# Stick-breaking attention by differences of value rows instead of explicit weights

**Trace summary.** One profiled execution on the slowest core, in us unless ns is written; L12 is line 12 of the kernel. 1 busy time (PEld: TensorE's weight loads), 2 busy tenths in 40 slices (PEclk: granted clock), 3 DMA queues, 4 the chain that ended last, 5 costly groups with the idle time before them and its releaser, 6 DMA issues.

```text
span 470.7 us, 7414 instructions
## 1 busy us (share of the span) xinstructions
PE 403.4 (86%) x2662; PEld 306.5 (65%) x2662; DVE 291.1 (62%) x393; ACT 255.8 (54%) x355; POOL 119.7 (25%) x176
## 2 busy tenths in 40 slices
PE   4999999999979799799998634999999999978700
PEld 3887788888857477578886523777777777746400
DVE  3526633445470799933301275799999999968654
ACT  4656231444532879621347740788788878666300
POOL 0475100341420000001327633122222223200731
PEclk9999999999998999999999955999999999999965
DMA  7965202222341400016932587799999999999558
GB/s 240 271 179 183 95 11 82 89 91 91 134 135 50 141 2 1 2 46 226 415 119 81 162 357 221 243 351 377 284 327 317 284 308 347 308 313 339 185 187 306
DMA packets 39908, 92.95 MB, mean 197 GB/s; under 512 B 12080, under 2 KB 12080, under 8 KB 39872
## 3 DMA queue, kind: packets, MB, share of 16 engines
q1 hardware_dynamic: 30800, 69.87, 44.5%
q0 software_dynamic: 5088, 16.06, 10.5%
q10 hardware_dynamic: 3984, 6.56, 3.8%
HBM read 81.27 MB, written 13.04 MB: 200 GB/s over the span
## 4 chain that ended last, share of the span: by engine, by line
PE 42%; DMA 16%; DVE 8%; ACT 8%; issue 5%; POOL 3%; SPq 1%; ACTq 1%; POOLq 0%; DVEq 0%
PE bank L1490 12%; PE bank L1492 11%; PE bank L1491 11%; DMA raw<-in_w_up_dram 5%; DMA raw<-in_w_down_dram 5%; DVE left L1110 2%; ACT xn L918 2%; PE bank L1813 2%; DMA normed_tokens<-xn 2%; DMA raw<-expert_rows,early_y 2%; DMA xs<-normed_tokens,idx_cur 1%; POOL rstd L506 1%; DVE stick L1112 1%; DMA expert_rows<-yout 1%; PE bank L1517 1%
## 5 line engine op out<-in xcount | busy, mean ns | idle before, releaser
L1362 DVE TENSOR_TENSOR wlo<-raw,whi 128x2048 fp32r<-128x2048 f32 x47 | 107.4, 2286 | 13.1 <-ACT whi L951 13.0
L1490 PE MATMUL bank<-whi,xT_hi 128*128 128x512 f32 x224 | 93.6, 418 | 2.3 <-DVE wlo L1049 2.3
L951 ACT ACTIVATE whi<-raw 128x2048 fp32r<-128x2048 f32 x45 | 86.1, 1913 | 11.0 <-DMA raw<-in_w_up_dram 6.4
L1491 PE MATMUL bank<-wlo,xT_hi 128*128 128x512 f32 x224 | 89.1, 398 | 0.0
L1492 PE MATMUL bank<-whi,xT_lo 128*128 128x512 f32 x224 | 89.1, 398 | 0.0
L1490 PE MATMUL bank<-whi,xsT_hi 128*96 128x512 f32 x128 | 52.4, 409 | 3.6 <-DVE xsT_lo L1368 3.4
L1490 PEld LDWEIGHTS bank<-whi,xT_hi 128*128 128x128 f32 x224 | 43.0, 192 | 12.8 <-issue 4.6
L1492 PE MATMUL bank<-whi,xsT_lo 128*96 128x512 f32 x128 | 51.1, 399 | 0.0
L1491 PE MATMUL bank<-wlo,xsT_hi 128*96 128x512 f32 x128 | 50.9, 398 | 0.0
L1492 PEld LDWEIGHTS bank<-whi,xT_lo 128*128 128x128 f32 x224 | 43.0, 192 | 9.7
L1491 PEld LDWEIGHTS bank<-wlo,xT_hi 128*128 128x128 f32 x224 | 43.2, 193 | 7.7
(11 more groups left out here) (210 smaller groups left out, 670.6 us busy)
## 6 DMA issues: line engine op xcount, KB each, us to landing
raw<-in_w_gate_dram SPq DMA_DIRECT2D x32, 512.0 KB, 5.3
raw<-in_w_up_dram SPq DMA_DIRECT2D x32, 512.0 KB, 7.8
raw<-in_w_down_dram SPq DMA_DIRECT2D x32, 512.0 KB, 5.7
raw<-in_w_in_dram SPq DMA_DIRECT2D x9, 1024.0 KB, 5.4
expert_rows<-yout POOLq DMA_DIRECT2D x16, 384.0 KB
raw<-in_w_out_dram SPq DMA_DIRECT2D x4, 1024.0 KB, 5.1
x_sb<-in_x_prompt_dram SPq DMA_DIRECT2D x8, 256.0 KB, 6.2
normed_tokens<-xn ACTq DMA_DIRECT2D x4, 512.0 KB, 5.0
```

Of the source, the lines that this page charges most:

```text
L951: act.activation(whi[SPLIT_OF[m3]][:, :], eraw[slot][:, :], ACT.Copy).then_inc(m_hi, 1)
L1362: dve.tensor_tensor(wlo[SPLIT_OF[m3]][:, :], eraw[slot][:, :], whi[SPLIT_OF[m3]][:, :].bitcast(F32), ALU.subtract).then_inc(m_lo, 1)
L1490: pe.matmul(acc, x_hi, w_hi, start=start, stop=False)
L1491: pe.matmul(acc, x_hi, w_lo, start=False, stop=False)
```

**Timings so far.**

- runs: 472.25, 472.42, 465.75 us
- profiled execution: 472.51 us, span 470.7 us
- TensorE (PE) busy: 403.4 us, 86%
- VectorE (DVE) busy: 291.1 us, 62%
- ScalarE (ACT) busy: 255.8 us, 54%
- GpSimd (POOL) busy: 119.7 us, 25%
- mean granted clock of TensorE: 0.947
- attention stage: about 152 to 203 us of the span

**Task.**

```python
def stick_breaking(q, k, v, q_pos, k_pos):
    z = jnp.einsum('bqhd,bshd->bhqs', q, k).astype(jnp.float32) * (SB_HEAD_DIM ** -0.5)
    causal = k_pos[None, :] < q_pos[:, None]
    log_beta = jax.nn.log_sigmoid(z)
    log_keep = jnp.where(causal, log_beta - z, 0.0)
    rest = lax.cumsum(log_keep, axis=3, reverse=True) - log_keep
    w = jnp.where(causal, jnp.exp(log_beta + rest), 0.0)
    return jnp.einsum('bhqs,bshd->bqhd', w.astype(v.dtype), v)
```

**Modification.** The weight of key s is the difference of two neighbouring running products. Summed by parts, an output is the sum over s of (1 - running product from s on) times (value row s - value row s-1). The second sigmoid and VectorE's product with it go for the prompt units. The transposed running products p are copied to SBUF as 1 - p, by the scale and bias of the same copy. For the two sample units the weights are made as differences of neighbouring running products, by a subtraction in the place of the product. Each of the four value tiles is stored to the output, a copy of it shifted by one row is made by transfers from SBUF to SBUF on SyncE's queue, and GpSimd subtracts it in place; the first prompt value product waits for all four. The running products have three buffers. The mask's last column resets the scan, so that the rows of `keep` and `ends` lose their spare columns.

```diff
-    WIDTH = (4 * P, 3 * P, 3 * P + 1)
-    SEGMENTS = (((3, 0),), ((2, 0),), ((1, 0), (0, 2 * P + 1)))
+    WIDTH = (4 * P, 3 * P, 3 * P)
+    SEGMENTS = (((3, 0),), ((2, 0),), ((1, 0), (0, 2 * P)))
...
-        left = sb("left", [P, 2 * (CB + 1)], stack=st_b)
-        stick = [sb(f"stick{i}", [P, 2 * (CB + 1)], stack=st_b) for i in range(3)]
+        left = [sb(f"left{i}", [P, 2 * CB], stack=st_b) for i in range(3)]
+        v_above = [sb(f"v_above{i}", [P, CB], stack=st_b) for i in range(2)]
...
-            for n in range(3, U_ALL):
+            for n in range(3, 2 * NB + 2):
+                load_unit(n)
+            for t in range(NT - 1):
+                sp_.wait_ge(v_ok, t + 1)
+                if t >= 2:
+                    sp_.wait_ge(dv_ok, t - 1)
+                sp_.dma_start(v_above[t % 2][1:P, :], v_sb[0:P - 1, t, :]).then_inc(ld_va[t % 2], 16)
+                if t:
+                    sp_.dma_start(v_above[t % 2][0:1, :], v_sb[P - 1:P, t - 1, :]).then_inc(ld_va[t % 2], 16)
+            for n in range(2 * NB + 2, U_ALL):
                 load_unit(n)
...
-            pool.memset(maskneg[:, P:P + 1], -NEG).then_inc(pc, 1)
+            pool.memset(maskneg[:, P - 1:P], -NEG).then_inc(pc, 1)
...
+            link(pool.memset(v_above[0][0:1, :], 0.0))
+            for t in range(NT - 1):
+                pool.wait_ge(ld_va[t % 2], (16, 32, 48, 64)[t])
+                if t < NT - 2:
+                    pool.wait_ge(ld_va[(t + 1) % 2], (16, 32, 48, 64)[t + 1])
+                pool.wait_ge(v_out[t % 2], 16 * (t // 2 + 1))
+                pool.tensor_tensor(v_sb[:, t, :], v_sb[:, t, :], v_above[t % 2][:, :], ALU.subtract).then_inc(dv_ok, 1)
             pool.wait_ge(w_used, NU)
...
-            def sticks(i):
+            def keeps(i):
...
                     act.activation(own_keep[:, r, 0:DEC], own, ACT.Sigmoid, scale=-1.0).then_inc(keep_ok, 1)
-                    act.activation(b_[:, 0:CB], z[:, :], ACT.Sigmoid)
-                    act.activation(b_[:, CB:CB + DEC], own, ACT.Sigmoid).then_inc(stick_ok, 1)
                     return
...
-                act.activation(k2, z, ACT.Sigmoid, scale=-1.0).then_inc(keep_ok, 1)
-                act.activation(b2, z, ACT.Sigmoid).then_inc(stick_ok, 1)
+                act.activation(keep[r][:, :].rearrange("p (a n) -> p a n", a=2), banks[:, b0:b0 + 2, 0:w], ACT.Sigmoid,
+                               scale=-1.0).then_inc(keep_ok, 1)
...
-                    act.activation(spread[i % 2][0:p, a, 0:n], TURNED[a][0:p, 0:n], ACT.Copy).then_inc(wT_ok, 1)
+                    if j == "s":
+                        act.activation(spread[i % 2][0:p, a, 0:n], TURNED[a][0:p, 0:n], ACT.Copy).then_inc(wT_ok, 1)
+                    else:
+                        act.activation(spread[i % 2][0:p, a, 0:n], TURNED[a][0:p, 0:n], ACT.Copy, scale=-1.0, bias=1.0)\
+                           .then_inc(wT_ok, 1)
...
-                    n = 2 * W_PITCH[r] - 1
-                    link(dve.tensor_tensor_scan(left[:, n::-1], k_[:, n::-1], e_[:, n::-1], 0.0, ALU.mult, ALU.add))
-                dve.wait_ge(stick_ok, i + 1)
-                dve.tensor_tensor(b_[:, 0:n], b_[:, 0:n], left[:, 1:n + 1], ALU.mult).then_inc(w_ok, 1)
+                    dve.tensor_tensor(left_[:, 0:end], left_[:, 1:end + 1], left_[:, 0:end], ALU.subtract).then_inc(left_ok, 1)
+                    return
+                n = 2 * WIDTH[r]
+                dve.tensor_tensor_scan(left_[:, n - 1::-1], keep[r][:, n - 1::-1], e_[:, n:0:-1], 0.0, ALU.mult, ALU.add)\
+                   .then_inc(left_ok, 1)
...
             def turn_weights(i):
...
-                pe.wait_ge(w_ok, i + 1)
+                pe.wait_ge(left_ok, i + 1)
...
-                            mm = pe.transpose(TURNED[a][:, k * P:(k + 1) * P], stick[i % 3][:, c:c + P], ident[:, :])
+                            mm = pe.transpose(TURNED[a][:, k * P:(k + 1) * P], left[i % 3][:, c:c + P], ident[:, :])
...
+                if i == 2:
+                    pe.wait_ge(dv_ok, NT - 1)
```

More of the change, by code:

```diff
@@ L140, in trunk_step @@
         identb = sb("identb", [P, P], BF16, stack=mix)
-        maskneg = sb("maskneg", [P, P + 1], BF16, stack=mix)
-        ends = [sb(f"ends{r}", [P, 2 * (WIDTH[r] + 1)], BF16, stack=mix) for r in range(3)]
+        maskneg = sb("maskneg", [P, P], BF16, stack=mix)
+        ends = [sb(f"ends{r}", [P, 1 + 2 * WIDTH[r]], BF16, stack=mix) for r in range(3)]
         own_keep = sb("own_keep", [P, 2, DEC + 1], stack=mix)
-        keep = [sb("keep0", [P, 2 * (WIDTH[0] + 1)], stack=mix)]
+        keep = [sb("keep0", [P, 2 * WIDTH[0]], stack=mix)]
         ws = ckT[:, :, 0:P]
         st_k = ExitStack()
-        keep += [sb(f"keep{r}", [P, 2 * (WIDTH[r] + 1)], stack=st_k) for r in (1, 2)]
+        keep += [sb(f"keep{r}", [P, 2 * WIDTH[r]], stack=st_k) for r in (1, 2)]
         st_a = ExitStack()
@@ L204, in trunk_step @@
         ld_raw = [sem(f"ld_raw{i}") for i in range(3)]
-        ld_g1, ld_ws, ld_gvb, ld_bs = sem("ld_g1"), sem("ld_ws"), sem("ld_gvb"), sem("ld_bs")
-        ld_qg, ld_kg, ld_wr, ld_br = sem("ld_qg"), sem("ld_kg"), sem("ld_wr"), sem("ld_br")
+        ld_g1, ld_ws, ld_gm = sem("ld_g1"), sem("ld_ws"), sem("ld_gm")
+        ld_qk, ld_wr, ld_br = sem("ld_qk"), sem("ld_wr"), sem("ld_br")
         ld_ck = [sem(f"ld_ck{i}") for i in range(2)]
@@ L225, in trunk_step @@
         k_out = [sem(f"k_out{i}") for i in range(2)]
-        st_out, v_out = sem("st_out"), sem("v_out")
+        st_out, v_out = sem("st_out"), [sem(f"v_out{i}") for i in range(2)]
+        dv_ok = sem("dv_ok")
+        ld_va = [sem(f"ld_va{i}") for i in range(2)]
         gm_tr, gmT_hi, gmT_lo = sem("gm_tr"), sem("gmT_hi"), sem("gmT_lo")
-        z_ok, keep_ok, stick_ok, w_ok = sem("z_ok"), sem("keep_ok"), sem("stick_ok"), sem("w_ok")
+        z_ok, keep_ok, left_ok = sem("z_ok"), sem("keep_ok"), sem("left_ok")
         own_ok = sem("own_ok")
@@ L291, in trunk_step @@
         NV = 1 + HEADS // 2
-        W_PITCH = [w + 1 for w in WIDTH]
         def blocks_of(r):
@@ L325, in trunk_step @@
         K_STORED = [16 * sum(m % 2 == i for m in range(NT, 2 * NT)) for i in range(2)]
+        V_STORED = [16 * sum(t % 2 == i for t in range(NT)) for i in range(2)]
         PC_IDENT, PC_MASK, PC_ENDS, PC_R = 1, 2, 3, 5
@@ L374, in _ @@
             load_unit(2)
-            sp_.dma_start(gvb[:, :], gm_v_norm_g.broadcast_to([P, CB])).then_inc(ld_gvb, 16)
+            sp_.dma_start(gvb[:, :], gm_v_norm_g.broadcast_to([P, CB])).then_inc(ld_gm, 16)
             for a in range(2):
                 sp_.dma_start(qg_col[a * HD:(a + 1) * HD, :], q_norm_g.rearrange("l d -> d l"), allow_slow_non_contiguous=True)\
-                   .then_inc(ld_qg, 16)
+                   .then_inc(ld_qk, 16)
             for a in range(2):
                 sp_.dma_start(kg_col[a * HD:(a + 1) * HD, :], k_norm_g.rearrange("l d -> d l"), allow_slow_non_contiguous=True)\
-                   .then_inc(ld_kg, 16)
-            sp_.dma_start(kg[:, :], k_norm_g.broadcast_to([P, HD])).then_inc(ld_kg, 16)
-            sp_.dma_start(bs_col[:, :], gm_b_s[0].rearrange("g t -> t g"), allow_slow_non_contiguous=True).then_inc(ld_bs, 16)
+                   .then_inc(ld_qk, 16)
+            sp_.dma_start(kg[:, :], k_norm_g.broadcast_to([P, HD])).then_inc(ld_qk, 16)
+            sp_.dma_start(bs_col[:, :], gm_b_s[0].rearrange("g t -> t g"), allow_slow_non_contiguous=True).then_inc(ld_gm, 16)
             sp_.dma_start(wr[:, :, 0:NG], w_rg[0].rearrange("(k p) g -> p k g", p=P)).then_inc(ld_wr, 16)
@@ L413, in raw_free @@
                             sp_.wait_ge(st_out, 16)
-                            sp_.wait_ge(v_out, 16 * NT)
+                            for i in range(2):
+                                sp_.wait_ge(v_out[i], V_STORED[i])
                         else:
@@ L518, in _ @@
             link(pool.memset(maskneg[:, :], 0.0))
-            link(pool.affine_select(out=maskneg[:, 0:P], in_=maskneg[:, 0:P], compare_op=ALU.is_gt, fill=NEG, base=0,
+            link(pool.affine_select(out=maskneg[:, :], in_=maskneg[:, :], compare_op=ALU.is_gt, fill=NEG, base=0,
                                     pattern=[[-1, P]], channel_multiplier=1))
-            pool.memset(maskneg[:, P:P + 1], -NEG).then_inc(pc, 1)
+            pool.memset(maskneg[:, P - 1:P], -NEG).then_inc(pc, 1)
             pool.memset(own_keep[:, :, :], 0.0)
-            pool.memset(stick[2][:, :], 0.0)
             for r in range(3):
-                pool.memset(keep[r][:, :], 0.0)
                 link(pool.memset(ends[r][:, :], 0.0))
@@ L528, in _ @@
                     for t, c0 in SEGMENTS[r]:
-                        end = a * W_PITCH[r] + c0 + (t + 1) * P
+                        end = a * WIDTH[r] + c0 + (t + 1) * P
                         ins = pool.memset(ends[r][:, end:end + 1], 1.0)
@@ L551, in _ @@
             pool.dma_start(gv_sample[0, 0].rearrange("t g d -> t (g d)"), gvn[0:DEC, NT - 1, :]).then_inc(st_out, 16)
-            pool.wait_ge(ld_qg, 32)
```

(80 more changed lines are left out.)

**Effect.** The edit cost 6.8% of the run time.

The kernel takes 502.25 us (median of ten runs, 497.38 to 506.03) against 470.89 us before (ten runs), on the same chip: the ratio is 1.0678, with a 95% interval of 1.0615 to 1.074. It is slower, far beyond the forecast range of 458.5 to 470 us.

A forecast was written before the change was run, and what follows sets the result against it. TensorE was taken to bind most of the attention stage, VectorE its start and tail; 2.6 us at the start plus 3.0 us in the tail gave 472.25 - 5.6 = 466.6 us, likeliest median 465.5 us, range 458.5 to 470.

The forecast's parts named there:

- The step that failed: Attention stage: row-shifted SBUF-to-SBUF transfers take 2 to 3 us, so the differences are ready near 164 us, off the path.
- strongest rival: Row-shifted transfers take 12 us, differences ready near 182 us, 13 us late, about 480 us; chance 0.05 of over 2% slower.
- TensorE as the bound of the stage: Attention stage: TensorE, idle only 3.0 us for weights from 165.09 to 199.13 us, binds most; VectorE binds start and tail.
- the sum: Whole attention stage: about 2.6 us gained at its start plus 3.0 us in its tail, about 5.6 us in all.
- Its two terms: Start: shorter ScalarE and VectorE chain to the release at 165.09 us, about 2.6 us; tail: TensorE's waiting goes, 3.0 us.
- That nothing gives the gain back later: After attention: the projection and the expert weights' loads start as much earlier, so the about 5.6 us stay.

**Why the prediction was wrong.**

**The main cause.** Each value tile is shifted by a transfer of 127 rows, and that transfer runs at the pace of one DMA engine out of sixteen: in a run with a buffer for every tile, 26 GB/s at a DMA share of 0.07 (one of sixteen is 0.0625) while nothing else ran, about 10 us for 254 KB. Four of them, two of which also wait for a subtraction to free a buffer, keep TensorE waiting for 31.4 us before the first prompt value product. With each transfer sent as 112 rows and 15 rows, and all else as it was, a shift was there in 3.2 us instead of 13.6, the wait was gone and the kernel took 466.1 us instead of 502.3, a ratio of 0.9914 (0.9868 to 0.9961) to the kernel before.

The Trainium skill, "DMA: Bandwidth & Descriptors", in the section on why a DMA increments its semaphore by 16, states that the largest divisor up to 16 that both sides' slowest dimension allows sets the number of engines, and names 127 partitions as a case that gets one. The runs agree, by the 26 GB/s and by the split.

**The step that failed** is that the row-shifted transfers take 2 to 3 us and have the differences ready near 164 us, off the path. The two late transfers took 13.3 and 13.6 us from issue to the subtraction, and the differences were ready at 204.6 us. No row before showed a transfer from SBUF to SBUF or one of 127 rows; I took the 2 to 3 us from none, and gave a slowdown of over 2% a chance of 0.05, too small. The prediction named this failure as its strongest rival, with 12 us a transfer, the differences ready near 182 us, 13 us of delay and 480 us. Its wait was the one that came, but it gave no reason for the 12 us, and its delay was too small for two reasons. At 12 us a transfer the kernel's own order gives some 188 us and not 182, an estimate: the second value tile is there at 147 us in the profile before, the third and fourth transfers follow it, each behind a subtraction of 1.3 us, and two subtractions come last. And the first two transfers, at the pace of one engine together and with value stores beside them, kept GpSimd until 172.46 us, 26.4 us after the first issue.

**Handshakes**, the waits of the third and fourth transfers for a free buffer, were the smaller share. With a buffer for every tile and whole transfers, the wait was 22.1 us in one run: 9.3 us of the 31.4 are the two buffers' doing.

**TensorE as the bound of the stage** was right. With the rows split it had no wait for weights or differences from the second of the gate transposes (158.05 us) to the projection (193.75 us), though 10.7 us of busy time had left VectorE (291.1 to 280.4 us) and 9.9 us ScalarE (255.8 to 245.9 us). The projection then started 5.4 us earlier than before (199.13 us); the sum had forecast 5.6 us, 2.6 us at the start of the stage and 3.0 us in its tail. Its two terms measure: start of the prompt's value products 1.8 us earlier (171.57 to 169.81), though the chain's start, the table load of the sigmoid, lay 1.1 us later in that run (152.14 against 151.02), so 2.9 us for the forecast 2.6; and from there to the projection 23.9 us instead of 27.6, 3.6 us for the forecast 3.0. That 5.4 came so close to 5.6 is in part luck: both terms were larger, and the late start of the chain took the difference back.

**That nothing gives the gain back later** held only in part: of 5.4 us at the projection 3.7 us are left at the end of the span (470.7 to 467.0 us in the two profiles), and 0.9% or some 4 us in the timed ratio. Of the other 1.7 us, 1.4 are a longer wait of TensorE for the first rows gathered for the experts, 11.48 us instead of 10.11, first before and then with the rows split; why the gather came later stays open.

```profile
288.37 1.51 PE L1813 MATMUL bank<-ident,xs 96*128 96x96 f32 x8 [10.11 <-DMA xs<-normed_tokens,idx_cur]
```

```profile
284.05 1.51 PE L1829 MATMUL bank<-ident,xs 96*128 96x96 f32 x8 [11.48 <-DMA xs<-normed_tokens,idx_cur]
```

**What the loss is made of.** At the projection's start the changed kernel is 32.3 us late: 31.4 us of waiting, about 2.6 us of slow matmuls after it, 1.7 us of a later start, net of what the shorter chain gains there (without the wait the first prompt value product would have begun at 173.3 us, against 171.57), less 3.6 us of gain from there to the projection as with the rows split, which makes 32.1, so that 0.2 us stay open. The slow matmuls: from the first to the second prompt value product 5.5 us (204.73 to 210.25) against 3.0 us with the rows split (169.81 to 172.77), as the granted clock had fallen to 0.50 in the idle stretch. The later start: ScalarE waited 2.94 us for a value store ahead of the first prompt sigmoid; with the rows split that wait was gone, so the whole transfers had held up the store. And the table load lay 2.0 us later than before (153.02 against 151.02), partly by TensorE's clock in the products ahead of it: from 138 to 150 us the granted clock was 0.72, and 0.86 before. In the run with the rows split and the last value store freed it was 1.00 there and the table load came at 149.46 us; whether the change has a share in this, one profile of each does not show.

**What to carry to other kernels.**

Look at the row count of each transfer before pricing it: 254 KB sent as 127 rows at once were there after 13.6 us, and sent as 112 and 15 rows after 3.2. A new transfer on the critical chain whose shape has no row in the trace is the term to doubt first, more than the compute that it replaces. When engines beside the bound are relieved, only the bound's own idle time comes back: 10.7 us less of VectorE's work were worth 5.4 us at the next stage.

**What the runs showed of the hardware that was not expected.**

The 127-row transfers held up the engine that issues them: the issue of a single row of 2 KB behind two of them kept SyncE for 11.41 us, and took 0.55 us with the rows split. Other transfers suffered too: the load of a weight tile of 1 MB, issued behind the fourth, landed in 14.7 us, and in 5.2 us with the rows split.

GpSimd's subtraction and VectorE's scan get in each other's way. With the rows split, two scans of VectorE took 5.23 us while GpSimd subtracted, and 3.93 us in the run without subtractions, 1.30 us more. The timelines of VectorE, with split rows and then without differences (each row is two scans, 768 and then 1024 columns wide):

```profile
164.93 5.23 DVE L1128 TENSOR_TENSOR_SCAN left<-keep,ends 128x768 f32<-128x768 f32 x2
```

```profile
164.98 3.93 DVE L1113 TENSOR_TENSOR_SCAN left<-keep,ends 128x768 f32<-128x768 f32 x2
```

GpSimd pays in the same way: of its two subtractions beside these scans one took 2.72 us instead of 1.28. In a run with the rows split, in which moreover ScalarE had no store to wait for, a subtraction beside a scan took 2.76 us, while that scan took its usual 1.75 us; so it is not always both that pay. The Trainium skill, "GPSIMD Engine Reference", section 1, states that GpSimd shares its SBUF interfaces with VectorE and contends with its instructions that have two SBUF inputs. These scans have two, and the trace agrees, by the 1.30 us and the 2.76 us.
